# Memory units of a fused two-model kernel: order of turnings, weighings and output pieces, and a weight split in two halves

## The chip, the cores and the metric

One core of one Trainium2 chip runs the whole kernel. The metric is device time in microseconds (us) of one execution, as the median of several runs.

## The reference

Two small transformer stacks run one after the other on an activation of 512 tokens by 1024 features, in float32. What matters here is the first layer of the first stack: a projection, a windowed attention of 16 heads, and beside it an attention over a memory of 256 tokens; both results side by side go through an output matrix and are added to the activation.

```python
for l in range(DEPTH):
    h = rms_norm(x, mix_norm[l])
    kv = mem_n @ w_mem_kv[l]
    mk = kv[..., :MEM_W].reshape(B, MEM_LEN, MEM_HEADS, MEM_HEAD_DIM)
    mv = kv[..., MEM_W:].reshape(B, MEM_LEN, MEM_HEADS, MEM_HEAD_DIM)
    if kind == 0:
        mixed, mq = attn_mixer(h, positions, attn_w_in[j], attn_sinks[j])
    ...
    mo = memory_attention(mq, mk, mv)
    x = x + jnp.concatenate([mixed, mo], axis=-1) @ w_out[l]
    x = x + squared_relu_mlp(rms_norm(x, mlp_norm[l]), w_up[l], w_down[l])
```

In `memory_attention` the scores of 512 queries against 256 keys, scaled, go through a softmax and are multiplied with the values, for 4 heads of 128.

## The kernel before

The activation lies in SBUF with features on the partitions: 8 tiles of 128 x 512. Every dense product is made from three matmuls per tile of 128 x 128 weights (high by high, high by low, low by high part), so each weight is split first: ACT copies `w_raw` to its rounded high part `w_hi` (L1425), DVE subtracts to get `w_lo` (L1853). Weights come in slabs of up to 16 tiles; slab s uses buffer s % 2 of `w_raw`, `w_hi` and `w_lo`. SP fetches a slab once `lo_done` says that its buffer's last split is made.

The engines run queues of their own, written out by hand, and meet at semaphores. Order in each queue is the order in the code.

The first attention is a list of 20 units: 0 to 15 window units, 16 to 19 memory units (one block of 128 tokens each, 4 heads). For unit n:

- PE: `scores(n)` (L1003), `turn_probs(n)`, eight transposes of the exponentials (L1014), `weigh(n)`, 16 matmuls with the values (L1024), `turn_out(n)`, four transposes of the normalised result (L1036). Scores run two units ahead.
- DVE: `front(n)` scales the scores and finds the maximum (L2030, L2033, L2048); `back(n)` takes the reciprocal (L2059) and, after `weigh(n)`, scales the result into `tmp` (L2062); `finish(n)` reads the turned result from PSUM into `mixA_hi` (L2093) and `mixA_lo` (L2095) and counts `ot_ready`. In DVE's queue the order at step n is `front(n + 2)`, `back(n)`, `finish(n - 1)`, then a weight split where the table `MEM_SPLITS` has one (steps 16 and 17: the two first slabs of the output product).
- ACT: exponentials of unit n + 1 (L1527), the copy of the turned probabilities of unit n to `pt` (L1538), then the high part of such a split.

`turn_out(n)` waits for `o_ready` of its own unit and for `ot_ready` of unit n - 1.

Between these, PE works on the output product `out1_0` already. `first_out(q, k0, k1)` makes the tiles k0 to k1 of 12 of output tile q in PSUM bank 6 + q, three matmuls each (L919); tiles 0 to 7 come from the window units, 8 to 11 from the memory units. The table `OUT_FILL` puts (0, 0, 4), (0, 4, 8) and (1, 0, 4) at the steps 17, 18 and 19. Tiles 8 to 11 of both are made in `product` after the attention, and the other six slabs in a loop (L885).

When the first output tile is complete (`mm_done`), ACT and DVE split the third slab (12 tiles, 1536 columns); DVE has first added the tile to the activation (L1940), and POOL then squares that tile for the next norm (L687). PE's next slab waits for that split. In the loop behind it, DVE makes the normed activation's low part `xg_lo` (L1950) after each tile, and POOL squares each tile (L691) and adds it up (L693).

Of the kernel before, what the change touches and what calls it, by code (L numbers as in the profile page):

```python
# [8 lines left out]
F32 = mybir.dt.float32  # L9
# [3 lines left out]
ALU = mybir.AluOpType  # L13
ACT = mybir.ActivationFunctionType
AX_X = mybir.AxisListType.X

P = 128
# [148 lines left out]
def program(nc, a, out):  # L166
    def sem(name):
        return nc.alloc_semaphore(name)
# [143 lines left out]
    const_in = sem("const_in")  # L312
    x_in = [sem("x_in0"), sem("x_in1")]
    mem_in = sem("mem_in")
    win_in = sem("win_in")
    slab_in = [sem("slab_in0"), sem("slab_in1")]
    setup = sem("setup")
# [140 lines left out]
    Q = 4  # L458
# [369 lines left out]
    def _(pe):  # L828
# [163 lines left out]
        def scores(u):  # L992
            if u.n:
                pe.wait_ge(s_read, u.n)
            if u.kind == "memory" and u.layer == 0:
                pe.wait_ge(evac, EV0 + Q * (MEM_SLAB + 4))
            for i, (bank, col, off, n) in score_order(u):
                o, keys = ps[:, bank, col:col + n], u.k[i]
                if u.kind == "near":
                    o = o.rearrange("p (r c) -> p r c", c=SLAB_C)  # L1000
                else:
                    keys = keys[:, off:off + n]
                last = pe.matmul(o, u.q[i], keys, start=True, stop=True)  # L1003
            last.then_inc(s_ready, 1)
# [35 lines left out]
        def attention(us):  # L1040
            for u in us[:2]:
                if us is not SECTIONS["window"]:
                    scores(u)
            for n, u in enumerate(us):
                turn_probs(u)
                if n + 2 < len(us):
                    scores(us[n + 2])
                if n and us[n - 1].last:
                    turn_out(us[n - 1])
                if us is SECTIONS["window"] and n in MEM_UNITS:  # L1050
                    memory_slab(MEM_UNITS.index(n))
                if us is SECTIONS["window"] and n in OUT_FILL:
                    first_out(*OUT_FILL[n])
                weigh(u)
            if us is SECTIONS["window"]:
                first_out(1, 4, 8)
            turn_out(us[-1])
            pe.wait_ge(ot_ready, us[-1].f + 1)

        def half_slab(s, b, bank, ready=None):  # L1060
# [357 lines left out]
    def _(act):  # L1418
        def split_high(s, q, w, i=0, stride=0):

            act.wait_ge(slab_in[q], 16 * (s // 2 + 1) + 8 * stride * i)

            if not (isinstance(i, int) and s < 2):
                act.wait_ge(mm_done, Q * (s - 1) + Q * stride * i)
            act.activation(w_hi[:, q, 0:w], w_raw[:, q, 0:w], ACT.Copy).then_inc(hi_done, 1)  # L1425
# [4 lines left out]
        def each_slab(p, epilogue, first=0, after=None):  # L1430

            s0, n2 = p.at["slab"], p.slabs // 2
            w = max(p.tiles, p.next_tiles) * P

            def body(i, split):
                for q in range(2):
                    ahead = p.name == "out1_0" and isinstance(i, int) and i == q == 0
                    if ahead:
                        split_high(s0 + 2, 0, p.tiles * P)
                    epilogue(i, q)  # L1440
                    if split and not ahead:
                        split_high(s0 + q + 2 + (2 * i if isinstance(i, int) else 0), q, w,
                                   0 if isinstance(i, int) else i, 2)
                    if isinstance(i, int) and after is not None:
                        after(2 * i + q)
            for i in range(first):
                body(i, True)
            if p.next_tiles:
                if first < n2:
                    with act.Fori(first, n2) as i:  # L1450
                        body(i, True)
            else:
                with act.Fori(0, n2 - 1) as i:
                    body(i, True)
                body(n2 - 1, False)
# [391 lines left out]
    def _(dve):  # L1847
# [30 lines left out]
        def epilogue(p):  # L1878
            s0 = p.at["slab"]

            def block_done(i, q, b):
                dve.wait_ge(mm_done, 2 * Q * i + (Q * (s0 + q) + Q // p.blocks * (b + 1)))

            def read(i, q, b):

                dve.wait_ge(evac, 2 * Q * i + (EV0 + Q * (s0 + q) + Q // p.blocks * (b + 1)))

            def first_scaled(i, q):
                j, us = 2 * i + q, SECTIONS["window"]
                bank = 6 if j == p.slabs - 1 else 2 * q  # L1890
                for b in range(2):
                    block_done(i, q, b)
                    dve.tensor_tensor(proj[:, IN_TILES[j] + b, :], ps[:, bank + b, :], r_bc[:], ALU.mult)\
                        .then_inc(evac, Q // 2)
                    if b == 0 and 2 <= j < p.slabs - 1:
                        rope(2 * (j - 2))
                        rope(2 * (j - 2) + 1)
                    if j == p.slabs - 1:
                        front(us[b], b)

            def buffers_free(i, q):

                dve.wait_ge(lo_done, 2 * i + (s0 + q + 2))

            def relu2(i, q):
                buffers_free(i, q)
                for b in range(2):
                    block_done(i, q, b)
                    dve.tensor_tensor(tmp[:, b, :], ps[:, 2 * q + b, :], r_bc[:], ALU.mult).then_inc(evac, Q // 2)
                for b in range(2):  # L1910
                    read(i, q, b)
                    dve.scalar_tensor_tensor(out=tmp[:, b, :], in0=tmp[:, b, :], scalar=0.0, in1=tmp[:, b, :],
                                             op0=ALU.max, op1=ALU.mult).then_inc(hval, 1)
                for b in range(2):
                    j = 4 * i + (2 * q + b)
                    dve.wait_ge(hid_h, j + (p.at["hid"] + 1))
                    dve.tensor_tensor(pick(hid_lo, j), tmp[:, b, :], pick(hid_hi, j).bitcast(F32), ALU.subtract)\
                        .then_inc(hid_ready, 1)

            def swiglu(i, q):  # L1920
                j = 2 * i + q
                buffers_free(i, q)
                for b in range(2):
                    block_done(i, q, b)
                    dve.tensor_tensor(tmp[:, b, :], ps[:, 2 * q + b, :], r_bc[:], ALU.mult).then_inc(evac, Q // 2)  # L1925
                read(i, q, 1)
                dve.wait_ge(silu_done, j + (p.at["swi"] + 1))
                dve.tensor_tensor(tmp[:, 1, :], tmp[:, 0, :], tmp[:, 1, :], ALU.mult).then_inc(hval, 1)  # L1928
                dve.wait_ge(hid_h, j + (p.at["hid"] + 1))
                dve.tensor_tensor(pick(hid_lo, j), tmp[:, 1, :], pick(hid_hi, j).bitcast(F32), ALU.subtract)\  # L1930
                    .then_inc(hid_ready, 1)

            def resid(i, q):
                bank = 2 * q
                if p.name == "out1_0" and isinstance(i, int) and i == 0:
                    bank = 6 + q
                for b in range(p.blocks):
                    m = 2 * p.blocks * i + (p.blocks * q + b)
                    block_done(i, q, b)
                    dve.scalar_tensor_tensor(out=pick(x, m), in0=ps[:, bank + b, :], scalar=p.alpha, in1=pick(x, m),  # L1940
                                             op0=ALU.mult, op1=ALU.add).then_inc(evac, Q // p.blocks)
                if p.name == "out1_0" and isinstance(i, int) and i == q == 0:
                    split_low(s0 + 2, 0, p.tiles * P)
                if not p.last or p.next_norm == NORMS - 1:
                    return
                for b in range(p.blocks):
                    m = 2 * p.blocks * i + (p.blocks * q + b)
                    dve.wait_ge(xg_h, m + (DT * gained(p.next_norm) + 1))
                    g = vec[:, bass.ds(m + (VEC["norm"] + DT * p.next_norm), 1)]
                    dve.scalar_tensor_tensor(out=pick(xg_lo, m), in0=pick(x, m), scalar=g,  # L1950
                                             in1=pick(xg_hi, m).bitcast(F32), op0=ALU.mult, op1=ALU.subtract)\
                        .then_inc(xg_ready, 1)

            return {"proj": first_scaled, "relu2": relu2, "swiglu": swiglu,
                    "resid": resid}[p.kind]
# [810 lines left out]
```

## Time and profile before

| | |
|---|---|
| median of 3 runs | 3283.05 us (3282.6 to 3284.55) |
| profiled execution | 3285.07 us, span 3283.3 us |
| granted TensorE clock, mean | 0.995 |
| PE busy | 3229.6 us (98%), 15310 matmuls |
| PE's weight loads | 2645.4 us (81%), beside the matmuls |
| DVE busy | 1785.4 us (54%) |
| ACT busy | 1139.1 us (35%) |
| POOL busy | 418.0 us (13%) |
| DMA | 293.19 MB, mean 89 GB/s |

The span is the time from the first to the last instruction in the trace. A busy share is that of the whole span. PE is the engine with the least idle time; where it stands idle is read from a timeline, which lists instructions in order of start and tells in brackets how long the engine was idle before one and which instruction ended that. The ends of matmuls are modelled and overlap the next start, so lengths of PE's steps are best taken from start to start.

### The profile page before, as it was taken

Reading aid. Unit: us, or ns where it says so; the run is one execution under the profiler, and the core shown is the slowest. Engines: PE = TensorE matmul, PEld = TensorE weight load, DVE = VectorE, ACT = ScalarE, POOL = GpSimd, SP = SyncE. Lnnn points to the kernel's source line nnn. Section 1 sums busy time; section 2 is a strip of 40 time slices with the busy share of each in tenths; the row PEclk is TensorE's granted clock in tenths of the full one; section 3 lists DMA queues with packets and bytes.
Section 4 is the critical chain, followed back from the end, with each engine's and each line's share of the span. In section 5 each row is a group of like instructions: output and inputs, shape, how many; then the busy total and the mean of one; then the engine's idle time right before and its main releaser. Section 6 shows DMA issues by size and latency. Waiting matters only on the chain. (4 is left out here: it accounts for less than half of the span.)

```text
span 3283.3 us, 40524 instructions
## 1 busy us (share of the span) xinstructions
PE 3229.6 (98%) x15310; PEld 2645.4 (81%) x15310; DVE 1785.4 (54%) x1928; ACT 1139.1 (35%) x1315; POOL 418.0 (13%) x319
## 2 busy tenths in 40 slices
PE   7999999999899999999999999999999999999998
PEld 6887888877788888888877888888888877888887
DVE  7775534459653445544575654345444575664344
ACT  4453312249432223322342433223322342533221
POOL 1001000110100025000252120003000143130002
PEclk9999999999999999999999999999999999999999
DMA  3112222322122224222211122324222221122322
GB/s 150 65 59 71 103 102 90 111 100 71 65 90 102 90 103 122 95 96 98 94 65 52 52 103 80 111 85 134 92 101 97 82 77 54 63 90 83 109 85 82
DMA packets 46196, 293.19 MB, mean 89 GB/s; under 512 B 5424, under 2 KB 5936, under 8 KB 17936
## 3 DMA queue, kind: packets, MB, share of 16 engines
q1 hardware_dynamic: 44640, 287.04, 24.9%
q0 software_dynamic: 1456, 4.79, 0.9%
q8 instruction: 67, 1.10, 0.1%
q14 instruction: 33, 0.27, 0.0%
HBM read 289.70 MB, written 2.10 MB: 89 GB/s over the span
## 5 line engine op out<-in xcount | busy, mean ns | idle before, releaser
L1853 DVE TENSOR_TENSOR w_lo<-w_raw,w_hi 128x2048 fp32r<-128x2048 f32 (+1 forms) x285 | 664.8, 2333 | 242.7 <-ACT w_hi L1425 242.4
L885 PE MATMUL ps<-xg_hi,w_hi 128*128 128x512 f32 x1920 | 749.7, 390 | 2.2 <-DVE w_lo L1853 2.2
L885 PE MATMUL ps<-xg_hi,w_lo 128*128 128x512 f32 x1920 | 747.1, 389 | 0.0
L885 PE MATMUL ps<-xg_lo,w_hi 128*128 128x512 f32 x1920 | 747.0, 389 | 0.0
L1425 ACT ACTIVATE w_hi<-w_raw 128x2048 fp32r<-128x2048 f32 (+1 forms) x287 | 542.7, 1891 | 535.1 <-PE ps L885 357.5
L885 PE MATMUL ps<-hid_hi,w_hi 128*128 128x512 f32 x1216 | 473.3, 389 | 0.1
L885 PE MATMUL ps<-hid_hi,w_lo 128*128 128x512 f32 x1216 | 473.1, 389 | 0.0
L885 PE MATMUL ps<-hid_lo,w_hi 128*128 128x512 f32 x1216 | 473.1, 389 | 0.0
L885 PEld LDWEIGHTS ps<-xg_hi,w_hi 128*128 128x128 f32 x1920 | 360.4, 188 | 79.2 <-issue 4.9
L885 PEld LDWEIGHTS ps<-xg_lo,w_hi 128*128 128x128 f32 x1920 | 360.4, 188 | 76.3 <-issue 1.4
L885 PEld LDWEIGHTS ps<-xg_hi,w_lo 128*128 128x128 f32 x1920 | 360.4, 188 | 74.9
L1925 DVE TENSOR_TENSOR tmp<-ps,r_bc 128x512 f32<-128x512 f32 x176 | 121.2, 691 | 308.3 <-PE ps L885 293.1
L1940 DVE SCALAR_TENSOR_TENSOR x<-ps,x 128x512 f32 (+1 forms) x104 | 71.9, 692 | 360.0 <-PE ps L885 356.8
L885 PEld LDWEIGHTS ps<-hid_hi,w_hi 128*128 128x128 f32 x1216 | 228.3, 188 | 48.9 <-issue 1.5
L885 PEld LDWEIGHTS ps<-hid_lo,w_hi 128*128 128x128 f32 x1216 | 228.3, 188 | 47.3
L885 PEld LDWEIGHTS ps<-hid_hi,w_lo 128*128 128x128 f32 x1216 | 228.3, 188 | 47.2
L687 POOL TENSOR_TENSOR ssq<-x 128x512 f32<-128x512 f32 x9 | 9.3, 1038 | 1940.8 <-DVE x L1940 1729.9
L1471 ACT ACTIVATE hid_hi<-tmp 128x512 f32 x88 | 55.7, 633 | 374.5 <-DVE tmp L1928 374.5
L1066 PE MATMUL ps<-xg_hi,w_hi 128*128 128x512 f32 x384 | 157.0, 409 | 0.0
L1066 PE MATMUL ps<-xg_hi,w_lo 128*128 128x512 f32 x384 | 151.2, 394 | 0.0
L1066 PE MATMUL ps<-xg_lo,w_hi 128*128 128x512 f32 x384 | 151.1, 393 | 0.0
L1469 ACT ACTIVATE tmp<-tmp 128x512 f32<-128x512 f32 x88 | 55.6, 632 | 269.0 <-DVE tmp L1925 269.0
(357 smaller groups left out, 4025.5 us busy)
## 6 DMA issues: line engine op xcount, KB each, us to landing
w_raw<-up_dram SPq DMA_DIRECT2D x120, 1024.0 KB, 4.8
w_raw<-in_dram SPq DMA_DIRECT2D x42, 1024.0 KB, 4.8
w_raw<-down_dram SPq DMA_DIRECT2D x32, 1024.0 KB, 4.8
w_raw<-down_dram SPq DMA_DIRECT2D x32, 768.0 KB, 4.3
w_raw<-down_dram SPq DMA_DIRECT2D x32, 640.0 KB, 3.8
w_raw<-out_dram SPq DMA_DIRECT2D x14, 1024.0 KB, 4.8
w_raw<-out_dram SPq DMA_DIRECT2D x8, 768.0 KB, 4.4
w_raw<-memk_dram SPq DMA_DIRECT2D x4, 1024.0 KB, 5.3
```

Source lines behind the costliest of these rows:

```text
L687: pool.tensor_tensor(ssq[:], x[:, 0, :], x[:, 0, :], ALU.mult).then_inc(ssq_ready, 1)
L885: last = pe.matmul(to, (w_hi, w_lo)[wp][:, q, t:t + P], parts[xp], start=(k == 0 and m == 0), stop=(k == p.ktiles - 1 and m == 2))
L1066: last = pe.matmul(ps[:, bank, :], (w_hi, w_lo)[wp][:, s % 2, t:t + P], (xg_hi, xg_lo)[xp][:, k, :], start=(k == 0 and m == 0), stop=(k == ...
L1425: act.activation(w_hi[:, q, 0:w], w_raw[:, q, 0:w], ACT.Copy).then_inc(hi_done, 1)
L1469: act.activation(tmp[:, 0, :], tmp[:, 0, :], ACT.Silu).then_inc(silu_done, 1)
L1471: act.activation(pick(hid_hi, j), tmp[:, 1, :], ACT.Copy).then_inc(hid_h, 1)
L1853: dve.tensor_tensor(w_lo[:, q, 0:w], w_raw[:, q, 0:w], w_hi[:, q, 0:w].bitcast(F32), ALU.subtract)\
L1925: dve.tensor_tensor(tmp[:, b, :], ps[:, 2 * q + b, :], r_bc[:], ALU.mult).then_inc(evac, Q // 2)
L1940: dve.scalar_tensor_tensor(out=pick(x, m), in0=ps[:, bank + b, :], scalar=p.alpha, in1=pick(x, m), op0=ALU.mult, op1=ALU.add).then_inc(eva ...
```

## The change

In PE's queue of the attention: at step 17 `weigh(17)` goes ahead of the piece (0, 0, 4); at the steps 18 and 19 the piece goes ahead of `turn_out(n - 1)`, where it stood behind it; the last piece (1, 4, 8), which stood ahead of `turn_out(19)`, becomes (1, 4, 6) ahead of it and (1, 6, 8) behind it. The test for the window section goes away; the function is called for that section alone. The number of matmuls is the same.

In the output stage, the third slab's split is made in two halves of 768 columns each on ACT and on DVE, with the new semaphore `out_hi` for the first half, `hi_done` for the second, and `lo_done` after DVE's second.

```diff
--- before.py
+++ after.py
@@ -312,6 +312,7 @@
     const_in = sem("const_in")
     x_in = [sem("x_in0"), sem("x_in1")]
     mem_in = sem("mem_in")
+    out_hi = sem("out_hi")
     win_in = sem("win_in")
     slab_in = [sem("slab_in0"), sem("slab_in1")]
     setup = sem("setup")
@@ -1045,16 +1046,18 @@
                 turn_probs(u)
                 if n + 2 < len(us):
                     scores(us[n + 2])
+                if n in OUT_FILL and n + 2 >= len(us):
+                    first_out(*OUT_FILL[n])
                 if n and us[n - 1].last:
                     turn_out(us[n - 1])
-                if us is SECTIONS["window"] and n in MEM_UNITS:
+                if n in MEM_UNITS:
                     memory_slab(MEM_UNITS.index(n))
-                if us is SECTIONS["window"] and n in OUT_FILL:
+                weigh(u)
+                if n in OUT_FILL and n + 2 < len(us):
                     first_out(*OUT_FILL[n])
-                weigh(u)
-            if us is SECTIONS["window"]:
-                first_out(1, 4, 8)
+            first_out(1, 4, 6)
             turn_out(us[-1])
+            first_out(1, 6, 8)
             pe.wait_ge(ot_ready, us[-1].f + 1)
 
         def half_slab(s, b, bank, ready=None):
@@ -1436,7 +1439,11 @@
                 for q in range(2):
                     ahead = p.name == "out1_0" and isinstance(i, int) and i == q == 0
                     if ahead:
-                        split_high(s0 + 2, 0, p.tiles * P)
+                        act.wait_ge(slab_in[0], 16 * (s0 // 2 + 2))
+                        act.wait_ge(mm_done, Q * (s0 + 1))
+                        for n, done in enumerate((out_hi, hi_done)):
+                            h = slice(6 * P * n, 6 * P * (n + 1))
+                            act.activation(w_hi[:, 0, h], w_raw[:, 0, h], ACT.Copy).then_inc(done, 1)
                     epilogue(i, q)
                     if split and not ahead:
                         split_high(s0 + q + 2 + (2 * i if isinstance(i, int) else 0), q, w,
@@ -1940,7 +1947,12 @@
                     dve.scalar_tensor_tensor(out=pick(x, m), in0=ps[:, bank + b, :], scalar=p.alpha, in1=pick(x, m),
                                              op0=ALU.mult, op1=ALU.add).then_inc(evac, Q // p.blocks)
                 if p.name == "out1_0" and isinstance(i, int) and i == q == 0:
-                    split_low(s0 + 2, 0, p.tiles * P)
+                    dve.wait_ge(out_hi, 1)
+                    dve.tensor_tensor(w_lo[:, 0, 0:6 * P], w_raw[:, 0, 0:6 * P], w_hi[:, 0, 0:6 * P].bitcast(F32),
+                                      ALU.subtract)
+                    dve.wait_ge(hi_done, s0 + 3)
+                    dve.tensor_tensor(w_lo[:, 0, 6 * P:12 * P], w_raw[:, 0, 6 * P:12 * P],
+                                      w_hi[:, 0, 6 * P:12 * P].bitcast(F32), ALU.subtract).then_inc(lo_done, 1)
                 if not p.last or p.next_norm == NORMS - 1:
                     return
                 for b in range(p.blocks):
```

## Rows read from the trace of the kernel before

**Rows 1.** Windows: us, busy PE, PEld, DVE, ACT, POOL; clock; DMA; GB/s

```profile
257.40:283.18 25.78, 20.68 (x130) 17.74 (x128) 13.65 (x19) 5.67 (x11) 0.00 (x0) 1.00 0.18 62
```

**Rows 2.** Timeline of PE, units 17, 18; columns: start, us, what, [idle before]

```profile
254.80 1.04 PE L1014 MATMUL ps<-ident,sc 128*128 128x128 f32 x8
255.67 1.89 PE L1003 MATMUL ps<-mk,proj 128*128 128x256 f32 x8
257.40 0.60 PE L1036 MATMUL ps<-ident,tmp 128*128 128x128 f32 x4
258.80 0.50 PE L919 MATMUL ps<-mixA_hi,w_hi 128*128 128x512 f32 x1 [0.80 <-DVE w_lo L1853]
...
261.66 1.95 PE L1024 MATMUL ps<-mv,pt 128*128 128x128 f32 x16
263.44 1.04 PE L1014 MATMUL ps<-ident,sc 128*128 128x128 f32 x8
265.88 0.63 PE L1036 MATMUL ps<-ident,tmp 128*128 128x128 f32 x4 [1.39 <-DVE mixA_lo L2095]
266.26 0.47 PE L919 MATMUL ps<-mixA_hi,w_hi 128*128 128x512 f32 x1
```

**Rows 3.** Timeline of PE, from unit 19's weighing to the third output slab

```profile
276.54 1.95 PE L1024 MATMUL ps<-mv,pt 128*128 128x128 f32 x16
278.24 0.48 PE L919 MATMUL ps<-mixA_hi,w_hi 128*128 128x512 f32 x1
...
281.07 0.60 PE L1036 MATMUL ps<-ident,tmp 128*128 128x128 f32 x4
283.18 0.50 PE L919 MATMUL ps<-mixA_hi,w_hi 128*128 128x512 f32 x1 [1.51 <-DVE mixA_lo L2095]
...
289.93 0.49 PE L885 MATMUL ps<-mixA_hi,w_hi 128*128 128x512 f32 x1 [1.02 <-DVE w_lo L1853]
```

**Rows 4.** Timeline of DVE, units 17 and 16

```profile
261.25 0.17 DVE L2059 RECIPROCAL rec<-rowsum 128x4 f32<-128x4 f32 x1
263.72 0.69 DVE L2062 TENSOR_TENSOR tmp<-ps,rec 128x512 f32<-128x512 f32 x1 [2.30 <-PE ps L1024]
...
265.04 0.69 DVE L2095 TENSOR_TENSOR mixA_lo<-ps,mixA_hi 128x512 fp32r<-128x512 f32 x1
265.65 2.28 DVE L1853 TENSOR_TENSOR w_lo<-w_raw,w_hi 128x2048 fp32r<-128x2048 f32 x1
```

**Rows 5.** Timeline of ACT, copy of unit 17, unit 19's last exponential

```profile
256.14 1.00 ACT L1538 ACTIVATE pt<-ps 128x1024 f32<-128x1024 f32 x1
...
263.40 0.18 ACT L1527 ACTIVATION_READ_ACCUMULATOR sc<-sc,nmx 128x1 f32 x1
```

**Rows 6.** Timelines of ACT, POOL and DVE, third output slab

```profile
286.29 1.49 ACT L1425 ACTIVATE w_hi<-w_raw 128x1536 fp32r<-128x1536 f32 x1 [13.32 <-PE ps L919]
...
287.14 1.04 POOL L687 TENSOR_TENSOR ssq<-x 128x512 f32<-128x512 f32 x1 [251.71 <-DVE x L1940]
...
287.82 1.98 DVE L1853 TENSOR_TENSOR w_lo<-w_raw,w_hi 128x1536 fp32r<-128x1536 f32 x1 [0.82 <-ACT w_hi L1425]
```

**Rows 7.** Timelines of ACT and DVE, the kernel's first slab, in halves

```profile
10.66 1.99 ACT L1807 ACTIVATE w_hi<-w_raw 128x1024 fp32r<-128x1024 f32 x2
...
11.73 2.36 DVE L2575 TENSOR_TENSOR w_lo<-w_raw,w_hi 128x1024 fp32r<-128x1024 f32 x2
```

**Rows 8.** Timelines of POOL and DVE, loop of output slabs

```profile
300.61 1.29 POOL L693 TENSOR_TENSOR ssq<-ssq,sq 128x512 f32<-128x512 f32 x1
...
300.67 1.79 DVE L1950 SCALAR_TENSOR_TENSOR xg_lo<-x,vec,xg_hi  x1 [1.43 <-ACT xg_hi L1481]
...
308.54 0.75 DVE L1950 SCALAR_TENSOR_TENSOR xg_lo<-x,vec,xg_hi  x1 [1.15 <-ACT xg_hi L1481]
```

**Rows 9.** Timeline of PE, matmuls soon after its start

```profile
14.47 0.63 PE L1272 MATMUL ps<-xg_hi,w_hi 128*128 128x512 f32 x1
14.90 0.63 PE L1272 MATMUL ps<-xg_lo,w_hi 128*128 128x512 f32 x1
```

## What the change will do to the time

> **What bounds the kernel now.** I read three views. The page first: PE is busy for 98% of the span, so nearly every microsecond that can be won is one in which PE stands still, and a step of PE's instructions is worth nothing by itself. Next the windows table over the stretch that the diff touches: from the first turning of unit 16's output to the first piece of `first_out(0, 8, 12)` there are 25.78 us, of which PE is busy 20.68, so 5.10 us are idle, at a granted clock of 1.00 [rows 1]. Last the timelines of PE, DVE and ACT of this stretch, which name the idle places: 0.80 us until the split of the first output slab is done, 1.39 us before `turn_out(17)`, as much before `turn_out(18)` (same pattern, one row stands for both), 1.51 us before `first_out(0, 8, 12)`; and beyond the stretch 1.02 us before the third output slab [rows 2, 3]. The reader is to see why the two middle ones are there. PE issues `weigh(n)` and at once `turn_probs(n + 1)` and `turn_out(n)`; but `turn_out(n)` waits for the high and low parts of unit n - 1, which DVE's queue makes after `back(n)`, and `back(n)` waits for `weigh(n)`. From the start of `weigh(17)` at 261.66 to `turn_out(17)` at 265.88 is 4.22 us, of which PE fills only its own 1.78 us of weighing and 0.87 us of transposes [rows 2]. The pieces of `first_out`, 2.8 us each, stand behind the wait instead of in front of it.
>
> **Steps, taken from starts and not from durations** (matmul records overlap). Weighing takes 1.70 us up to a piece (276.54 to 278.24) and 1.78 up to transposes (261.66 to 263.44); eight transposes of `turn_probs` 0.87 (254.80 to 255.67); four transposes of `turn_out` 0.38 (265.88 to 266.26), I take 0.39; a piece of 12 matmuls 2.83 (278.24 to 281.07), so one of six matmuls about 1.46 [rows 2, 3]. DVE's chain: `weigh` to `turn_out` 4.22 us as above; `turn_out(19)` at 281.07 to the first piece behind it at 283.18 is 2.11 us, ended by the low part of unit 19 [rows 3].
>
> **Weighing ahead of the first piece.** `turn_out(16)` starts at 257.40 and stays. `weigh(17)` follows at 257.79 instead of 261.66. Its turned weights are ready: ACT's copy starts at 256.14 and takes 1.00 [rows 5], so 0.65 us to spare. The piece then starts at 257.79 + 1.70 = 259.49; before it started at 258.80, at the end of the split, which now has passed. So the wait of 0.80 is covered by weighing, with 0.7 us to spare.
>
> **Pieces between turnings.** I go on by the steps: piece to 262.32, `turn_probs(18)` to 263.19, `first_out(0, 4, 8)` to 266.02, `turn_out(17)` to 266.41, `weigh(18)` to 268.19, `turn_probs(19)` to 269.06, `first_out(1, 0, 4)` to 271.89, `turn_out(18)` to 272.28, where `weigh(19)` starts. What must be ready on this way: for `turn_out(17)` the parts of unit 16. DVE has the new `weigh(17)` result by about 259.9 but is in `front(19)` until its reciprocal at 261.25 is done; then the chain of 263.72 to 265.88, 2.16 us, gives 263.6, and PE comes at 266.02. For `turn_out(18)`: 266.41 + 4.22 = 270.6, PE comes at 271.89. For `first_out(1, 0, 4)`, the split that ran at 265.65 for 2.28 moves to about 263.3 and ends by 265.6, needed at 269.06 [rows 4]. For `weigh(18)`: ACT's exponentials end at 263.6 as before and the copy takes 1.0, so 264.6 against 266.41 [rows 5]. Nothing of this is late; the next margin is 1.3 us. `weigh(19)` comes at 272.28 instead of 276.54: 4.26 us.
>
> **The last piece in two halves.** After `weigh(19)` two tiles (six matmuls) lie ahead of `turn_out(19)` and two behind it. PE reaches `turn_out(19)` at 272.28 + 1.70 + 1.46 = 275.44, but the parts of unit 18 are out only at 272.28 + 4.22 = 276.50: a new idle of 1.06. It then has 0.39 + 1.46 = 1.85 us of work against a chain of 2.11: 0.26 idle more. The chain alone is 6.33 us, before it was 6.64 (276.54 to 283.18): 0.31 won. So `first_out(0, 8, 12)` starts at 278.61 instead of 283.18, **4.57 us sooner**; idle goes from 5.10 to about 1.3, and the rest is from restarts after idle.
>
> **The weight split in halves.** Before: ACT 1.49 us from 286.29, DVE 1.98 us from 287.82, PE at 289.93 after 1.02 idle [rows 3, 6]. By halves of the same work ACT's first half would be out at about 287.1 and the second at 287.85 (two halves of 1024 columns take 1.99 us on ACT and 2.36 on DVE [rows 7], three quarters of that 1.5 and 1.8), and DVE could go from 287.15 to 288.95: 0.85 us sooner. That is the upper end. The rows of POOL speak against it. Its square of the first tile runs 287.14 to 288.18, exactly there [rows 6]. Where POOL's sum started at 300.61, 0.06 us ahead of a DVE subtraction, that subtraction took 1.79 us [rows 8] instead of the 0.75 that the same one takes at 308.54: it ended 0.56 us after POOL's end, so only its last part ran. The split of before fits: 288.18 plus its 1.77 less 0.2 of start is 289.75, and it ended at 289.80. By that, the first half ends at 288.18 + 0.76 = 288.94 and the second one step of 0.87 later, at 289.81: no gain. If DVE wins the race by a hair, POOL stands in front of the second half, which then ends at about 289.9: 0.1 us lost. The rows are nearest to the block, so I take 0.0, between -0.1 and +0.85.
>
> The Trainium skill (SBUF — State Buffer, "Who interferes with whom") says that a DVE instruction with two SBUF inputs and a GpSimd one that reads SBUF exclude each other for the whole instruction, whoever came first. By that rule this edit gives 0.0, and the sum is 4.6; without it 5.4. The trace agrees with the rule: 1.79 us against 0.75.
>
> **Sum.** The profiled execution took 3285.07 us (span 3283.3), 2.0 above the median of 3283.05; a stretch that gets shorter on PE moves both alike. Behind it PE runs from slab to slab, and its later waits are for DVE and ACT, which themselves start from PE's work; nothing there stands at a fixed time. 4.57 - 0.0 = 4.6: **3278.5 us**, 0.14% less. What the measurement can tell is about 0.2%, or 6.6 us.
>
> **Rivals.** (1) The halves pay: POOL does not block them, 4.6 + 0.85 = 5.4, 3277.6. For it: the two starts are only 0.01 us apart, so the order can fall either way. Against: both orders of a strict block give nothing. Chance 0.20. (2) The chain through DVE is longer in the new order than in the old rows, since `weigh(17)` now ends while DVE is busy and the later steps follow one another without slack; if each of the three `turn_out` waits kept 0.5 us, 3.1 would be left, 3280.0. Against: margins of 2.4 and 1.3 us at the first two. Chance 0.13. (3) The time is given back later, by a wait that stands still: 3282 to 3283. Against: nothing there waits for a transfer. Chance 0.06. (4) Slower: the granted clock. In the first microseconds of the kernel, after PE's idle start, matmuls of this size follow each other by 0.43 us [rows 9], the lower level of 1.2 GHz, where they need 0.23 here at 2.4 GHz. If the new pattern of idle let the clock fall in the output stage, each matmul would cost 0.20 more: from 23 matmuls on the gain is gone, from 56 on it is over 0.2% slower (3289.7). Against: idle of 1.39 to 1.51 us left the clock at 1.00 [rows 1, 3], and the new idle is shorter. Chance 0.03. The forecast itself has 0.55; 0.03 are left for more than I count.
>
> The range takes in 5.4 won with the half microsecond by which runs lie under the median, and 3.1 won with as much above: 3276.8 to 3280.8. Faster by over 0.2% needs 6.6 us won, which only the rest and the edge of rival 1 give: 0.05. Slower is rival 4: 0.03. Within 0.2%: 0.92.
>
> **What would show it.** Right: no idle before the first piece, `turn_out(17)` and `turn_out(18)`; about 1.1 us before `turn_out(19)` and 0.3 behind it; the stretch 21.2 us instead of 25.78. The halves: DVE's two subtractions beside POOL's square, one of them stretched, and PE idle still about 1.0 us before the third output slab; were that 0.2 us, rival 1 holds. Wrong: an idle before `turn_out(18)`, or a clock under 1.00 between 257 and 290 us.

## The result, and the profile after

| | before | changed |
|---|---|---|
| median of 22 runs each | 3283.02 us (3279.38 to 3287.89) | 3276.72 us (3274.77 to 3279.09) |
| ratio | | 0.9979, 95% interval 0.9973 to 0.9986 |
| profiled execution, span | 3285.07, 3283.3 us | 3276.23, 3274.4 us |

The kernel became 6.3 us faster in the median, where 4.6 were forecast; 3276.72 lies 0.08 us under the low end of the range. The interval of the ratio stands for 4.6 to 8.9 us won, so the forecast's 4.6 lies at its very edge. The profiled span fell by 8.9 us. The page of the changed kernel (span; then busy time of each engine, share of the span and instructions):

```profile
span 3274.4 us, 40526 instructions
...
PE 3226.7 (99%) x15310; PEld 2644.1 (81%) x15310; DVE 1783.9 (54%) x1929; ACT 1139.1 (35%) x1316; POOL 420.4 (13%) x319
```

PE's busy time fell by 2.9 us only (3229.6 before). The rest of the 8.9 us is idle time that went.

**The stage.** Timeline of PE in the changed kernel, from the first turning of unit 16's output to the third output slab (start, length, what, in brackets the idle before), answering to [rows 2] and [rows 3]:

```profile
255.12 0.60 PE L1037 MATMUL ps<-ident,tmp 128*128 128x128 f32 x4
255.55 1.95 PE L1025 MATMUL ps<-mv,pt 128*128 128x128 f32 x16
257.26 0.48 PE L920 MATMUL ps<-mixA_hi,w_hi 128*128 128x512 f32 x1
...
260.10 1.03 PE L1015 MATMUL ps<-ident,sc 128*128 128x128 f32 x8
260.89 0.48 PE L920 MATMUL ps<-mixA_hi,w_hi 128*128 128x512 f32 x1
...
263.71 0.60 PE L1037 MATMUL ps<-ident,tmp 128*128 128x128 f32 x4
264.15 1.95 PE L1025 MATMUL ps<-mv,pt 128*128 128x128 f32 x16
...
266.73 0.47 PE L920 MATMUL ps<-mixA_hi,w_hi 128*128 128x512 f32 x1
...
269.56 0.60 PE L1037 MATMUL ps<-ident,tmp 128*128 128x128 f32 x4
270.00 1.95 PE L1025 MATMUL ps<-mv,pt 128*128 128x128 f32 x16
271.70 0.47 PE L920 MATMUL ps<-mixA_hi,w_hi 128*128 128x512 f32 x1
...
274.21 0.63 PE L1037 MATMUL ps<-ident,tmp 128*128 128x128 f32 x4 [0.88 <-DVE mixA_lo L2107]
...
276.35 0.50 PE L920 MATMUL ps<-mixA_hi,w_hi 128*128 128x512 f32 x1
...
283.17 0.49 PE L886 MATMUL ps<-mixA_hi,w_hi 128*128 128x512 f32 x1 [1.08 <-DVE w_lo L1954]
```

The window over the stage in the changed kernel (us, busy PE, PEld, DVE, ACT, POOL, granted clock, DMA share, GB/s), answering to [rows 1]:

```profile
255.12:276.35 21.23, 20.24 (x129) 17.43 (x127) 13.65 (x19) 5.56 (x11) 0.00 (x0) 1.00 0.22 75
```

The three waits of 0.80, 1.39 and 1.40 us are gone; `weigh(17)` at 255.55 follows `turn_out(16)` directly, and the pieces of 12 matmuls fill the time up to each turning. One wait stands before `turn_out(19)`, 4.21 us after the start of `weigh(19)` at 270.00. From 255.12 to 276.35 are 21.23 us instead of 25.78 [rows 1], with 0.99 us of idle (21.23 less 20.24) instead of 5.10: **4.55 us won, 4.57 were forecast.** The step to the third output slab is 6.82 us instead of 6.75 (283.18 to 289.93 in [rows 3]). Timelines of ACT, POOL and DVE there, answering to [rows 6]:

```profile
279.47 1.58 ACT L1446 ACTIVATE w_hi<-w_raw 128x768 fp32r<-128x768 f32 x2 [11.43 <-PE ps L920]
...
280.31 1.04 POOL L688 TENSOR_TENSOR ssq<-x 128x512 f32<-128x512 f32 x1 [242.31 <-DVE x L1947]
...
280.35 1.82 DVE L1951 TENSOR_TENSOR w_lo<-w_raw,w_hi 128x768 fp32r<-128x768 f32 x1 [0.18 <-ACT w_hi L1446]
282.09 0.94 DVE L1954 TENSOR_TENSOR w_lo<-w_raw,w_hi 128x768 fp32r<-128x768 f32 x1
```

POOL's square started 0.04 us ahead of DVE's first half, and that took 1.82 us; the second, alone, took 0.94. PE is idle for 1.08 us as before (1.02). The halves cost 0.07 us.

So the place that the diff touches gives 4.48 of 8.9 us in this pair of profiles. The others lie where the diff changes nothing. Timelines of POOL, DVE and PE at 27 us, first the kernel before, then the changed one:

```profile
27.16 3.60 POOL L670 TENSOR_TENSOR mem_sq<-mem_raw 128x2048 f32<-128x2048 f32 x1 [26.33 <-PE ps L835]
...
27.27 3.78 DVE L2130 TENSOR_SCALAR rope_k<-rope_k 128x512 f32<-128x512 f32 x1
...
35.96 1.06 PE L1239 MATMUL ps<-ident,proj 128*128 128x128 f32 x8 [3.40 <-DVE proj L1893]
```

```profile
27.21 0.43 DVE L2142 TENSOR_SCALAR rope_k<-rope_k 128x512 f32<-128x512 f32 x1
...
27.45 3.65 POOL L671 TENSOR_TENSOR mem_sq<-mem_raw 128x2048 f32<-128x2048 f32 x1 [26.61 <-PE ps L836]
...
33.08 1.07 PE L1242 MATMUL ps<-ident,proj 128*128 128x128 f32 x8 [0.22 <-DVE proj L1900]
```

In the kernel before, POOL's first square of the memory started 0.11 us ahead of DVE's third step of the rotary angle, and that step took 3.78 us instead of 0.43. The norm's reciprocal stands behind it in DVE's queue, so PE's first transposes came at 35.96, after 3.40 us of idle. In the changed kernel DVE was 0.24 us ahead, and PE came at 33.08. By the start of `turn_out(16)` 2.28 us of this are left (257.40 against 255.12). After the third slab the lead is 6.76 us, at 1681.56 (1674.42 in the changed kernel) 7.14, at the end 9.05. The windows from there to the same matmul of a later slab (us, busy PE, PEld, DVE, ACT, POOL, granted clock, DMA share, GB/s), before and changed:

```profile
1681.56:1935.07 253.51, 252.13 (x1426) 202.30 (x1427) 166.32 (x199) 96.86 (x134) 94.03 (x71) 0.98 0.17 61
```

```profile
1674.42:1926.13 251.71, 249.05 (x1426) 200.38 (x1427) 166.31 (x199) 96.87 (x134) 94.05 (x71) 0.99 0.17 61
```

253.51 us against 251.71, the same work, with PE's idle time larger in the changed kernel (251.71 - 249.05 = 2.7 us against 1.4) and its granted clock 0.99 instead of 0.98: another 1.8 us.

### The profile page after: what moved, and what is told of

The parts are those of the page before. It is cut to its first block and busy times, and to the rows that moved or that the text cites. A ratio compares the mean times of both kernels' runs of the same rounds, so it can differ in the third digit from the quotient of the medians.

```text
span 3274.4 us, 40526 instructions
## 1 busy us (share of the span) xinstructions
PE 3226.7 (99%) x15310; PEld 2644.1 (81%) x15310; DVE 1783.9 (54%) x1929; ACT 1139.1 (35%) x1316; POOL 420.4 (13%) x319
```

## The experiments

Theory A: the stage gives what its steps say, and the remaining 1.7 us of the median lie in the race at 27 us (which of POOL and DVE starts first) and in the granted clock. Rival B: the change carries 6.3 us by itself, in the halves or later. The kernels ran in four groups, each group on one chip beside runs of the kernel before. Over the first result and these, the kernel before has 141 runs with a mean of 3283.71 us (standard error 0.23), the changed kernel 33 runs with 3276.74 (0.28): 7.0 us in the means, and 6.3 in the medians. I compare means here, because the runs of one kernel scatter over 4 to 9 us; the kernel before's means in the four groups lie from 3283.3 to 3284.1, so groups can be set side by side within 1 us.

**One part alone.** e1 keeps the changed order, with the split whole:

```diff
-                        for n, done in enumerate((out_hi, hi_done)):
-                            h = slice(6 * P * n, 6 * P * (n + 1))
-                            act.activation(w_hi[:, 0, h], w_raw[:, 0, h], ACT.Copy).then_inc(done, 1)
+                        split_high(s0 + 2, 0, p.tiles * P)
...
+                    split_low(s0 + 2, 0, p.tiles * P)
```

> The changed order of PE's queue, the split of the third output slab left whole. Theory A (the stage gives what the steps say, the rest of the 6.3 us lies in places the diff doesn't touch): from turn_out(16) to the first matmul of first_out(0, 8, 12) 21.2 us instead of 25.78, the third slab 6.75 us behind it as before; the stage 4.55 us shorter, 0.07 more than with the halves. Rival B (the halves carry the surplus of 1.7 us): only 4.5 us in the median.

Timeline of PE in e1:

```profile
255.06 0.60 PE L1036 MATMUL ps<-ident,tmp 128*128 128x128 f32 x4
...
274.16 0.63 PE L1036 MATMUL ps<-ident,tmp 128*128 128x128 f32 x4 [0.88 <-DVE mixA_lo L2097]
...
283.05 0.49 PE L885 MATMUL ps<-mixA_hi,w_hi 128*128 128x512 f32 x1 [1.02 <-DVE w_lo L1855]
```

The stage is as forecast: `turn_out(19)` again waits 0.88 us, and the slab's wait is 1.02. From 255.06 to 283.05 are 27.99 us, against 32.53 in the kernel before (257.40 to 289.93) and 28.05 in the changed one. The order has the whole gain in the trace. Median 3278.85 (11 runs, 3275.57 to 3284.42), mean 3279.07 with a standard error of 0.9; ratio 0.9986 (0.9977 to 0.9995). That is 4.5 us under its group's median, as rival B named; but three runs above 3281 pull it up, and with such an error the mean lies as near to one theory as to the other.

e2 is the kernel before with the halves alone, the last two parts of the change's diff:

```diff
+                        for n, done in enumerate((out_hi, hi_done)):
+                            h = slice(6 * P * n, 6 * P * (n + 1))
...
+                    dve.wait_ge(out_hi, 1)
```

> The kernel before with the split in halves alone. Theory A: POOL's square starts within 0.05 us of DVE's first half and excludes it, so the third slab comes 6.8 us after the first piece of (0, 8, 12), 0.0 to 0.1 later than before; median the same. Rival B: 0.8 to 1.7 us faster.

Timelines of POOL, DVE and PE in e2:

```profile
288.60 1.04 POOL L688 TENSOR_TENSOR ssq<-x 128x512 f32<-128x512 f32 x1 [253.34 <-DVE x L1945]
...
288.63 1.82 DVE L1949 TENSOR_TENSOR w_lo<-w_raw,w_hi 128x768 fp32r<-128x768 f32 x1 [0.18 <-ACT w_hi L1444]
290.37 0.94 DVE L1952 TENSOR_TENSOR w_lo<-w_raw,w_hi 128x768 fp32r<-128x768 f32 x1
...
291.46 0.49 PE L886 MATMUL ps<-mixA_hi,w_hi 128*128 128x512 f32 x1 [1.08 <-DVE w_lo L1952]
```

POOL is first by 0.03 us, the first half takes 1.82 us, PE waits 1.08. Median 3283.74, mean 3283.87 with a standard error of 0.7, ratio 0.9995 (0.9986 to 1.0004): no difference. The halves win nothing in the trace, and the times show no surplus that they carry.

**The race at 27 us taken away.** e3 and e4 add one wait on POOL, to the kernel before and to the changed one:

```diff
         pool.wait_ge(mem_in, 16)
+        pool.wait_ge(rope_step, 5)
         pool.tensor_tensor(mem_sq[:], mem_raw[:], mem_raw[:], ALU.mult).then_inc(mem_add, 1)
```

> The kernel before, with one wait on POOL: its first square of the memory waits until DVE's third step of the angle's turns is done. Theory A: in the profiled run of before that DVE step took 3.78 us instead of 0.43 because POOL had started 0.11 us ahead of it; with the wait it is 0.43 in every run, the first transposes of PE start at about 33.1 instead of 35.96 us, and the median falls by what share of the runs lost this race, up to 2.9 us; the slowest runs (3287.8) go away. Rival C (the race doesn't reach the end): the median stays.

> The changed kernel with the same wait on POOL. Theory A: against the kernel before with the wait, 4.5 us less in the median, and less scatter in both; the profiled run shows the DVE step at 0.43. Rival B (the change gives 6.3 by itself, also where the race is taken away): 6.3 us less than the kernel before with the wait.

Timelines of DVE and PE in e3:

```profile
26.93 0.43 DVE L2131 TENSOR_SCALAR rope_k<-rope_k 128x512 f32<-128x512 f32 x1
...
32.58 1.06 PE L1240 MATMUL ps<-ident,proj 128*128 128x128 f32 x8 [0.22 <-DVE proj L1894]
```

The step is back at 0.43 us and PE starts at 32.58. But the median fell only to 3282.85 (3283.35 in its group), with one run at 3288.79, so the scatter did not go away: the race is not its only source. This very profile shows another one. The race was won, and yet `turn_out(16)` comes later (258.09) than in the kernel before (257.40), which had lost it. A window ahead of it (columns as above), first in the kernel before, then in e3:

```profile
158.00:170.00 12.00, 10.74 (x91) 9.37 (x90) 10.06 (x26) 8.60 (x21) 0.00 (x0) 1.00 0.00 0
```

```profile
158.00:170.00 12.00, 11.29 (x71) 10.16 (x71) 7.36 (x16) 7.22 (x20) 0.00 (x0) 0.72 0.00 0
```

In e3 the granted clock was 0.72 there and not 1.00. A stretch at the lower level took back what the won race had given. e4 had a median of 3276.72 (3273.05 to 3281.77). Two of its ten runs, at 3281.6 and 3281.8, lie far above the others, though the race was won in all. The pair differs by 6.0 us in the means, with a standard error of 1.2: it tells nothing between A and B.

**Shifted.** I then thought that the surplus might be the position of later idle places against the stretches of low clock (theory D). e5, e6, e10 and e11 add 5 or 10 matmuls whose result nobody reads to the steadied kernels:

```diff
             if p.name == "out1_0":
+                for _ in range(5):
+                    pe.matmul(ps[:, 4, :], w_hi[:, 0, 0:P], mixA_hi[:, 0, :], start=True, stop=True)
                 for q in range(2):
                     first_out(q, 8, 12)
```

> The changed kernel with the wait on POOL, and 5 idle matmuls (128x512) ahead of first_out(0, 8, 12), about 1.14 us of PE. Plain sum: 1.1 us more than the changed kernel with the wait (3276.7), so 3277.9. Theory D (the surplus of about 1.5 us comes from where the kernel's later idle places fall against the stretches of low granted clock, so it changes with any shift): the surplus is gone, 3279 to 3280, and the profiled run has a low stretch more.

> The kernel before with the wait on POOL, and 10 idle matmuls in the same place, about 2.3 us of PE. Plain sum: 3282.85 + 2.3 = 3285.1. Theory D: this shift is one that finds fewer low stretches, so only 0.5 us more or so, 3283.3.

> The changed kernel with the wait on POOL and 10 idle matmuls, 2.3 us. Plain sum from e4 and e5: 3276.7 + 2.3 = 3279.0. If positions against the low stretches matter (theory D), off that by 1 to 2 us.

> The kernel before with the wait on POOL and 5 idle matmuls, 1.1 us. Plain sum: 3282.85 + 1.15 = 3284.0. Over all three fillings (0, 5, 10) the changed kernel should be 4.5 us below the kernel before if the stage is all there is (theory A); rival B, that the change itself carries 6.3, would show 6.3 in all three.

| idle matmuls | before, steadied: mean (runs) | changed, steadied: mean (runs) | difference |
|---|---|---|---|
| 0 | 3282.93 (11) | 3276.94 (10) | 6.0 |
| 5 | 3282.08 (11) | 3277.38 (11) | 4.7 |
| 10 | 3283.41 (11) | 3279.00 (11) | 4.4 |

Medians: e5 3277.57, e6 3283.66, e10 3279.45, e11 3283.20. Theory D named 3279 to 3280 for e5, which did not come, and 3283.3 for e6, which did; e10 came at the plain sum, and e11 0.8 us below its 3284.0. It is not borne out as a rule. With 1.14 and 2.27 us taken off for the matmuls (an estimate of 0.227 us each, the step between matmuls; it cancels in the difference), the 33 runs of the steadied kernel before have a mean of 3281.67 (standard error 0.42) and the 32 of the changed one 3276.63 (0.38): **5.0 us, with a standard error of 0.6.** That fits the 4.48 us of the traces; 6.3 is over two standard errors off. The medians of the two sets are 5.3 us apart.

**The race lost in every run.** e9 and e13 make DVE's step wait until POOL's first square is done:

```diff
+            if n == 0:
+                dve.wait_ge(mem_add, 1)
             rope_link(dve.tensor_scalar(rope_k[:], rope_k[:], -big, None, ALU.add))
```

> The kernel before, where DVE's third step of the angle's turns waits until POOL's first square of the memory is done: the lost race in every run. If that race is worth what the profiles show: the first transposes of PE at about 36 instead of 33 us, an idle of about 3.4 us before them, and 2.9 us or more above the kernel before with the steadying wait (3282.9): 3285.8 to 3287.5, with the runs of 3288 the usual ones. If the loss is absorbed later: 3283.

> The changed kernel with the race at 27 us lost in every run, as in e9. If the loss has the same price in both kernels: about 4 us above the changed kernel steadied, 3280.0 to 3281.5, and 4.5 us below e9 (3285.8); then no run of the changed kernel so far (3279.1 at most) looks like a lost one. If the changed kernel hides it: 3277.

PE in e9:

```profile
38.13 1.94 PE L1239 MATMUL ps<-ident,proj 128*128 128x128 f32 x8 [5.86 <-DVE proj L1893]
```

This cost more than I had aimed at: after the wait DVE's step also ran into POOL's next operation (2.64 us), so PE's idle was 5.86 us and not 3.4. e13 has the same idle of 5.86 us. Medians 3285.82 and 3281.85, means 3285.88 and 3280.76: 5.1 us apart (standard error 0.8). With the race won in all runs the change gives 5.0, with it lost in all runs 5.1; left to itself 7.0. The second pair is the weaker test: after the long idle the granted clock fell, from 35 to 42 us to 0.76 in e9's profile and to 0.53 in e13's, and its recorded mean is 0.9956 over the runs of e9 and 0.9951 over those of e13, so part of the 5.1 is the clock working against the changed kernel. In the changed kernel the loss is as visible (4.1 us above the steadied one) as in the kernel before (4.2), so it hides nothing. The kernel before, left alone, lies 2.0 us above its steadied set; the changed kernel 0.1 above its own. The set of the kernel before hangs on the 0.227 us per matmul, though: e3 alone, which has none, lies only 0.8 us below, with a standard error of 0.8. The surplus of 2.0 us (standard error 0.7) is there when POOL and DVE are left to race, and not seen when they are not.

**The rest of this question.** e14 is e1 with the wait on POOL, e15 the changed kernel without it but with the 5 idle matmuls, e12 the changed kernel again:

> The changed kernel as it is, beside the kernel before. Theory A with the race: the difference of the means is 4.5 plus the share of runs of the kernel before that lose the race by more than the changed kernel's do; 4.5 to 7. The median at 3276.5 to 3278.5.

> The changed order alone, split whole, with the wait on POOL. Theory A: 4.57 us in the stage, and so 3276.6 to 3278.3 (the kernel before steadied has 3281.7 to 3282.9); a tail above 3281 as in e1 (3 of 11 runs) should be gone if that was the race.

> The changed kernel without the steadying wait, with 5 idle matmuls at 275 us, long after the race. If the changed kernel by itself wins the race: 3276.7 + 1.1 = 3277.9, none above 3280.5. If the share is a matter of chance per program and the kernel before's share of about one half is the usual: mean 3279.9, and some runs at 3281 to 3283.

e12: median 3276.15, mean 3275.98. e14: median 3276.61, mean 3275.78, no run above 3278.89, so the order alone is enough. That e1's tail was the race isn't shown by it: e4 is steadied too and has such a tail, and the two highest runs of e1 and of e4 have all the lowest recorded clock of their sets, 0.994. e15: median 3276.04, mean 3276.35, one run of 11 at 3280.57; the mean is even 1.5 us under its plain sum. The recorded granted clock goes with that: its mean over the runs is 0.9955 for the kernel before, 0.9960 for the changed one, 0.9965 in e15, and 0.9956 in both steadied sets. 0.0005 of 3283 us is 1.6 us, as an estimate. Within the 119 runs of the kernel before in the four groups, the 21 at 0.997 have a mean of 3280.2 us and the 81 at 0.995 one of 3284.7. But the clock isn't all of the surplus: at equal recorded clock the 33 runs of the changed kernel lie 7.4 us (at 0.995), 5.6 (at 0.996) and 5.6 (at 0.997) below the kernel before.

**A version that beats both.** e7 holds POOL's square of the first tile until the third slab's split is done, on top of e4:

```diff
             wait(0)
+            if n == 1:
+                pool.wait_ge(lo_done, BY_NAME["out1_0"].at["slab"] + 3)
             pool.tensor_tensor(ssq[:], x[:, 0, :], x[:, 0, :], ALU.mult).then_inc(ssq_ready, 1)
```

> The changed kernel with the wait on POOL, and POOL's square of the first tile held until the third slab's split is done. If the exclusion of DVE and POOL is what eats the halves: DVE's two halves take about 0.95 us each, the idle before the third slab goes from 1.08 to about 0.2 us, and the stage is 0.8 to 0.9 us shorter. If something else stretched them: still about 1.0 us idle.

Timelines of DVE, POOL and PE in e7:

```profile
280.69 0.96 DVE L1954 TENSOR_TENSOR w_lo<-w_raw,w_hi 128x768 fp32r<-128x768 f32 x1 [0.18 <-ACT w_hi L1449]
281.57 0.95 DVE L1957 TENSOR_TENSOR w_lo<-w_raw,w_hi 128x768 fp32r<-128x768 f32 x1
...
282.69 1.39 POOL L691 TENSOR_TENSOR ssq<-x 128x512 f32<-128x512 f32 x1 [244.43 <-DVE w_lo L1957]
...
276.68 0.50 PE L923 MATMUL ps<-mixA_hi,w_hi 128*128 128x512 f32 x1
...
282.66 0.49 PE L889 MATMUL ps<-mixA_hi,w_hi 128*128 128x512 f32 x1 [0.22 <-DVE w_lo L1957]
```

With POOL out of the way the halves take 0.96 and 0.95 us, and PE waits 0.22 instead of 1.08. So it was POOL's square that ate the halves. The third slab comes 5.98 us behind the first piece (276.68 to 282.66) and not 6.82, which is 0.84 us sooner and 0.77 sooner than with the split whole (6.75). No run holds the square with the split whole, so how much of this the square alone would give isn't shown. By the prediction's 1.77 us for an undisturbed whole split, against the 1.98 of [rows 6], it would be about 0.2, as an estimate, and the halves' share about 0.6. Median 3273.29 (8 runs, mean 3273.9). e8, and e16 as a second sample of the same kernel, put DVE's `finish(n - 1)` ahead of `back(n)` as well, for the units 18 and 19:

```diff
+                early = u.kind == "memory" and us is SECTIONS["window"] and n >= 18
+                if early:
+                    finish(us[n - 1])
                 back(u)
-                if n and us[n - 1].last:
+                if n and us[n - 1].last and not early:
                     finish(us[n - 1])
```

> As e7, and in DVE's queue finish(n - 1) stands ahead of back(n) for the units 18 and 19. The parts of unit 18 are then out before PE reaches turn_out(19): its idle of 0.88 us goes to 0, the chain behind it still leaves 0.1 to 0.3. The stage from turn_out(16) to the first piece of (0, 8, 12) 20.4 instead of 21.23; together with e7 1.7 us less than the changed kernel with the wait: about 3275.0. If DVE's queue was not the cause, no change against e7.

> The version of e8 (order, split in halves with POOL's square held, finish ahead of back, POOL steadied): the stage 1.9 us shorter than in the changed kernel (1.06 before the first piece of (0, 8, 12), 0.85 at the third slab), so 3276.6 - 1.9 = 3274.7, between 3273 and 3275.5, 8 to 9.5 us below the kernel before.

Timelines of DVE and PE in e8:

```profile
270.33 0.69 DVE L2108 CAST mixA_hi<-ps 128x512 fp32r<-128x512 f32 x1 [3.30 <-PE ps L1040]
271.06 0.69 DVE L2110 TENSOR_TENSOR mixA_lo<-ps,mixA_hi 128x512 fp32r<-128x512 f32 x1
271.67 0.17 DVE L2074 RECIPROCAL rec<-rowsum 128x4 f32<-128x4 f32 x1
272.19 0.69 DVE L2077 TENSOR_TENSOR tmp<-ps,rec 128x512 f32<-128x512 f32 x1 [0.36 <-PE ps L1028]
...
273.31 0.60 PE L1040 MATMUL ps<-ident,tmp 128*128 128x128 f32 x4
...
275.42 0.50 PE L923 MATMUL ps<-mixA_hi,w_hi 128*128 128x512 f32 x1
```

The parts of unit 18 (270.33 and 271.06) are now made before the result of `weigh(19)` is read at 272.19, and `turn_out(19)` at 273.31 waits for nothing. From `turn_out(16)` at 255.25 to the first piece at 275.42 are 20.17 us, 1.06 less than in the changed kernel. Medians 3273.49 and 3275.21, together 14 runs with a mean of 3273.7, 10 us below the kernel before (ratios 0.9969, 0.9957 to 0.9981, and 0.9973, 0.9963 to 0.9984). Against the steadied changed kernel it is 3.0 us (standard error 0.6), where the steps say 1.9; both samples are small. Against e7 the medians show nothing; that step is shown by the trace alone.

## Why the prediction was wrong

**Right, the bound and the order.** The waits before the first piece, `turn_out(17)` and `turn_out(18)` went, in the order and for the reasons given. `weigh(19)` to `turn_out(19)` kept its 4.2 us, and the new wait stands there. The stage took 21.23 us where 21.2 was worked out. Two of the small steps were off and cancelled: `turn_out` to `weigh` 0.44 instead of 0.39, `turn_probs` to a piece 0.79 instead of 0.87.

**Right, the halves.** 0.0 was taken, between -0.1 and +0.85; they cost 0.07. The block read from one stretched subtraction [rows 8] was what happened. The trace agrees with the rule cited there, of SBUF — State Buffer in the Trainium skill, section "Who interferes with whom": 1.82 us beside POOL's square, 0.96 us when POOL is held. The upper end, 0.85, was what the halves and the moved square give together.

**Wrong, the step from the stage to the median.** The sum said that the stretch gets shorter and that the rest moves along unchanged, so that 4.6 us there are 4.6 us in the median, give or take the half microsecond of the runs shown. It is this step that failed, by 1.7 us in the median and 2.4 in the means, and the half microsecond was too small a term for it. That the median came 0.08 us below the range and not inside it is chance. The runs shown of the kernel before were three, over 2 us; 22 of it lie over 8.5 us and 22 of the changed one over 4.3. Two things outside the stage differ from execution to execution: which of POOL and DVE is first at 27 us, and how much low clock falls on PE's work (1.8 us of this pair of profiles). The kernel before's profile showed the first one plainly: a step of 3.78 us among equals of 0.43, and 3.40 us of idle on PE, the longest wait but the start's. It was the same kind of block, of DVE beside POOL, of which I made a term in the same text. I did not look for it, since it lay outside the diff. With both kernels set the same way there, the difference is 5.0 and 5.1 us, and the forecast of 4.6 is within a standard error of both (of the second with the reserve made above). So the 4.6 was taken off a base, 3283.05, of a kernel whose race was left to chance: from its steadied set, 3281.67, it would have led to 3277.1.

**The rivals.** Rival 1 (the halves pay) did not occur; its 3277.6 was nearer to the median for another reason. Rivals 2 and 3 named losses, and there was none. Rival 4, a lower clock in the stage: it stayed at 1.00. None of the rivals had a gain outside the stage, and "faster by over 0.2%" had 0.05 for it.

**Open.** In how many runs each kernel loses the race isn't shown. The times can't tell it: the runs of e13, where it is always lost, go from 3277.7 to 3282.8, and those of the changed kernel up to 3279.1. So it isn't shown either that the race makes all of the 2 us, nor how it and the clock share them. The profiles show how the race is decided. DVE's step starts 14.2 us after PE's first matmul in each of four kernels (before, changed, e1, e2). POOL's square waits for PE, and PE's first matmuls follow each other by 0.43 us, the lower level of 1.2 GHz, for 4.0, 4.8, 5.3 and 3.6 us in these four, and by 0.23 from there on; POOL's square starts 14.1, 14.4, 14.6 and 13.8 us after the first matmul, in the same order. The longer the low level lasts, the later POOL comes, and DVE wins. The changed kernel and e1 won, the kernel before and e2 lost; of all six profiles without a wait in the race, the four with the changed order won and the two with the old order lost. With even chances for each, the two orders would part like this once in 32 times, and yet the kernels have the same instructions up to 250 us. Whether it depends on the kernel's length or on how executions follow each other can't be told from so few. So up to 2 of the 7.0 us in the means may belong to this kernel's place and not to its change.

## What to carry to other kernels

Ahead of an instruction that waits for another engine's chain, put work of your own that is as long as the chain; and read the chain from start to start, since those steps held within 0.1 us. Before costing a split into halves, look which other engine starts at that moment on the same memory: it is worth its time only if that one is moved too. And when a forecast is smaller than the scatter of the runs, look through the whole trace for operations that take several times their usual length: such a race is a term of the range, wherever the diff is.

## What the runs showed that I had not expected

- A DVE `tensor_scalar` with one SBUF input and SBUF output, 128x512, float32, 0.43 us by itself, took 3.78 us behind a POOL tensor_tensor of 3.60 us that had started 0.11 us before it, and 0.43 us when it had started 0.24 us ahead. The Trainium skill (SBUF — State Buffer, "Who interferes with whom") counts `tensor_scalar` among the operations that can enter a mode on both port pairs and then contend with GpSimd, the one that issues first blocking the other for its whole instruction. The two rows agree with that.
- An order decided by 0.1 us at the start made PE's first transposes 2.88 us later, and 2.28 us of that were left at 255 us. Forced in all runs, with 5.86 us of idle on PE, the lost race cost 4.1 and 4.2 us of the means. What the unforced one costs at the end isn't shown by itself.
- The share of low clock differs between executions of one kernel: recorded means of 0.994 to 0.997, and 4.5 us between the means of the kernel before's runs at 0.995 and those at 0.997.
